# Low halves of the table chunks moved from GpSimd to VectorE in the expert stage, with VectorE's order set by chunk

### Which function is being tuned?

```python
def chunk(xc):                      # 128 tokens
    q = (xc @ wq).reshape(PEER_CHUNK, PEER_HEADS, 2, PEER_HALF)
    s = jnp.einsum('thpd,hpnd->thpn', q, keys)
    s_top, i_top = lax.top_k(s, PEER_TOPK)
    ...
    best_s, best_pos = lax.top_k(cand_s, PEER_TOPK)
    eid = jnp.take_along_axis(cand_i, best_pos, axis=-1)
    w = jax.nn.softmax(best_s.astype(jnp.float32), axis=-1).astype(xc.dtype)
    act = jax.nn.gelu(jnp.einsum('thkd,td->thk', jnp.take(u_tab, eid, axis=0), xc), approximate=False)
    return jnp.einsum('thk,thkd->td', w * act, jnp.take(v_tab, eid, axis=0))
```

### Which lines change?

VectorE makes all low halves of the 192 chunks of the stage (`low_half(n)`, two chunks ahead of TensorE; those that an earlier part of VectorE's program makes already, `LATE`, are skipped). GpSimd's loop of low halves between gathers goes; it issues the gathers alone. `weighed` is split into `product` and `product_low`, and one gathered row (its dot product or accumulation) is put between the two. The positions of the products and the number of gathered rows by chunk (`GATHERED`, still 16 a round) are set anew.

```diff
-        _k = 1 if _n < 4 or _n % 2 else 2
-        if _m == NPARK // 2 and _n < 2:
-            _k = 2 * _n
+        _k = 2 if 4 <= _n < 8 else 1
+        if _m == NPARK // 2 and _n < 4:
+            _k = (0, 1, 1, 2)[_n]
...
-LOW_DVE = LATE + [CH["v", j] for j in range(4 * NPARK, 4 * NG)]
+DENSE = CH["u", 4 * NPARK]
+LOW_DVE = set(LATE) | set(range(DENSE, DENSE + 12 * NPARK))
...
             gather(7)
-            n0 = CH["u", 4 * NPARK]
-            for n in range(12 * NPARK):
-                lows(min(n0 + n + 3, CH["v", 4 * NG - 1] + 2))
-                gather(GATHERED[n] + 6)
             gather(256)
...
-            def weighed(p, j):
+            def product(p, j):
...
                 e.tensor_tensor(vq, vq, wg[i][:, :, 32 * j:32 * j + 32], ALU.mult).then_inc(s["prod"], 1)
+
+            def product_low(p, j):
+                i = p % 2
                 e.wait_ge(s["prodh"], 4 * p + j + 1)
...
-            def low_half(key):
-                c = CH[key]
+            def low_half(n):
+
+                c = DENSE + n
                 r = RING[c]
-                e.wait_ge(s["hi"], r + 1)
...
+                if n < 12 * NPARK and c not in LATE:
+                    e.wait_ge(s["hi"], r + 1)
+                    e.tensor_tensor(Rl[:, r % NRING, :], raw[:, c % NRAW, :], Rh[:, r % NRING, :].bitcast(F32),
+                                    ALU.subtract).then_inc(s["lov"], 1)
...
-            for j in range(4):
-                weighed(0, j)
             for m in range(NPARK):
                 for n in range(12):
-                    if n < 4:
-                        weighed(2 * m + 1, n)
-                    elif n >= 8 and m < NPARK - 1:
-                        weighed(2 * m + 2, n - 8)
-                    if 6 <= n < 10:
-                        low_half(("v", 4 * (NPARK + m) + n - 6))
+                    low_half(12 * m + n + 2)
+                    if m == 0 and n < 8:
+                        now = (1, n - 4) if n >= 4 else None
+                    elif 1 <= n <= 4:
+                        now = (2 * m + 1, n - 1)
+                    else:
+                        now = (2 * m + 2, n - 8) if n >= 8 and m < NPARK - 1 else None
+                    if now:
+                        product(*now)
+                    gathered(GATHERED[12 * m + n] + 1)
+                    if now:
+                        product_low(*now)
                     gathered(GATHERED[12 * m + n + 1])
+                    if m == 0 and n == 3:
+                        for j in range(4):
+                            product(0, j)
+                        for j in range(4):
+                            product_low(0, j)
```

More of the change, by code:

```diff
@@ L2106, in vector_program @@
                                         ALU.is_equal, ALU.mult).then_inc(s["oh"], 1)
-            def weighed(p, j):
+            def product(p, j):
                 i = p % 2
-                v = gt[i][:, j, :]
-                vq = v.rearrange("p (q t) -> p q t", t=32)
+                vq = gt[i][:, j, :].rearrange("p (q t) -> p q t", t=32)
                 if p < 2:
@@ L2124, in weighed @@
                 e.tensor_tensor(vq, vq, wg[i][:, :, 32 * j:32 * j + 32], ALU.mult).then_inc(s["prod"], 1)
+            def product_low(p, j):
+                i = p % 2
                 e.wait_ge(s["prodh"], 4 * p + j + 1)
-                e.tensor_tensor(XGl[:, 4 * i + j, :], v, XGh[:, 4 * i + j, :].bitcast(F32), ALU.subtract
+                e.tensor_tensor(XGl[:, 4 * i + j, :], gt[i][:, j, :], XGh[:, 4 * i + j, :].bitcast(F32), ALU.subtract
                                 ).then_inc(s["prodl"], 1)
-            def low_half(key):
-                c = CH[key]
+            def low_half(n):
+                c = DENSE + n
                 r = RING[c]
-                e.wait_ge(s["hi"], r + 1)
-                e.tensor_tensor(Rl[:, r % NRING, :], raw[:, c % NRAW, :], Rh[:, r % NRING, :].bitcast(F32), ALU.subtract
-                                ).then_inc(s["lov"], 1)
+                if n < 12 * NPARK and c not in LATE:
+                    e.wait_ge(s["hi"], r + 1)
+                    e.tensor_tensor(Rl[:, r % NRING, :], raw[:, c % NRAW, :], Rh[:, r % NRING, :].bitcast(F32),
+                                    ALU.subtract).then_inc(s["lov"], 1)
             taken = 0
```

### What did one profiled run look like?

One profiled execution on the slowest core, in us unless ns is written; L12 is line 12 of the kernel. 1 busy time (PEld: TensorE's weight loads), 2 busy tenths in 40 slices (PEclk: granted clock), 3 DMA queues, 4 the chain that ended last, 5 costly groups with the idle time before them and its releaser, 6 DMA issues.

```text
span 2557.4 us, 31257 instructions
## 1 busy us (share of the span) xinstructions
PE 2327.2 (91%) x11413; PEld 1996.5 (78%) x11413; DVE 1805.9 (71%) x3381; ACT 910.8 (36%) x1510; POOL 1306.3 (51%) x772
## 2 busy tenths in 40 slices
PE   8999989899989999899799999989999995999878
PEld 8777777776878999899688888778878784866557
DVE  0254888865330999999498898988888897544452
ACT  2333333335233444344223333332332323344442
POOL 1421211123524555699488887877777773411111
PEclk9999899899999999999899999999999997987878
DMA  6223222242412454466798898988888872210111
GB/s 257 66 75 123 79 96 86 79 157 71 176 42 75 159 167 152 134 231 248 266 318 315 305 319 313 320 307 312 294 311 312 304 277 90 91 42 33 42 33 42
DMA packets 176471, 454.89 MB, mean 178 GB/s; under 512 B 13376, under 2 KB 80320, under 8 KB 174656
## 3 DMA queue, kind: packets, MB, share of 16 engines
q1 hardware_dynamic: 136240, 292.51, 33.6%
q0 software_dynamic: 36864, 134.23, 14.3%
q10 hardware_dynamic: 3216, 26.15, 2.7%
HBM read 408.80 MB, written 44.04 MB: 177 GB/s over the span
## 4 chain that ended last, share of the span: by engine, by line
DVE 45%; PE 40%; issue 9%; ACT 5%; DMA 1%; POOL 0%; DVEq 0%; ACTq 0%; SPq 0%; POOLq 0%
PE bank L663 9%; PE bank L664 9%; PE bank L665 9%; DVE ga L2155 8%; DVE gt L2124 7%; DVE y L2163 6%; DVE ohB L2105 4%; DVE cout L1827 3%; PE bank L811 2%; ACT XGh L1427 2%; PE bank L731 2%; DVE Rl L2133 2%; PE bank L1069 2%; DVE ohA L2104 1%; PE bank L709 1%
## 5 line engine op out<-in xcount | busy, mean ns | idle before, releaser
L1580 POOL TENSOR_TENSOR Rl<-raw,Rh 128x1024 fp32r<-128x1024 f32 x304 | 793.8, 2617 | 981.2 <-ACT Rh L1136 979.3
L663 PE MATMUL bank<-XAh,Rh 128*128 128x384 f32 (+1 forms) x1472 | 534.8, 363 | 15.0 <-POOL Rl L1580 9.1
L665 PE MATMUL bank<-XAh,Rl 128*128 128x384 f32 (+1 forms) x1472 | 520.7, 354 | 0.0
L664 PE MATMUL bank<-XAl,Rh 128*128 128x384 f32 (+1 forms) x1472 | 520.2, 353 | 0.0
L1136 ACT ACTIVATE Rh<-raw 128x1024 fp32r<-128x1024 f32 x380 | 395.3, 1052 | 125.1 <-DMA raw<-in_v 28.3
L999 PE MATMUL bank<-Rh,XGh 128*128 128x512 f32 x768 | 251.7, 410 | 66.9 <-DVE Rl L2133 58.4
L663 PEld LDWEIGHTS bank<-XAh,Rh 128*128 128x128 f32 x1472 | 279.7, 190 | 34.4 <-POOL Rl L1580 9.5
L664 PEld LDWEIGHTS bank<-XAl,Rh 128*128 128x128 f32 x1472 | 279.7, 190 | 17.9
L665 PEld LDWEIGHTS bank<-XAh,Rl 128*128 128x128 f32 x1472 | 278.5, 189 | 18.7
L1427 ACT ACTIVATE XGh<-gt 128x384 fp32r<-128x384 f32 x128 | 67.2, 525 | 556.1 <-DVE gt L2124 556.1
L1003 PE MATMUL bank<-Rh,XGl 128*128 128x512 f32 x768 | 245.4, 402 | 0.0
(11 more groups left out here) (270 smaller groups left out, 3737.5 us busy)
## 6 DMA issues: line engine op xcount, KB each, us to landing
raw<-in_u SPq DMA_DIRECT2D x128, 512.0 KB, 4.9
raw<-in_v SPq DMA_DIRECT2D x128, 512.0 KB, 4.3
wd<-wb ACTq DMA_DIRECT2D x12, 2048.0 KB, 7.4
wg<-wd SPq DMA_DIRECT2D x30, 768.0 KB
raw<-in_w_mod SPq DMA_DIRECT2D x32, 512.0 KB, 4.0
raw<-in_w_in SPq DMA_DIRECT2D x32, 512.0 KB, 3.4
gd<-pk SPq DMA_DIRECT2D x64, 192.0 KB, 1.9
gt<-gd SPq DMA_DIRECT2D x16, 768.0 KB, 11.0
```

The costliest lines, as they stand in the source:

```text
L663: e.matmul(o, sh, mh, start=first, stop=False)
L664: e.matmul(o, sh, ml, start=False, stop=False)
L665: return e.matmul(o, sl, mh, start=False, stop=last)
L1580: e.tensor_tensor(Rl[:, r % NRING, :], raw[:, n % NRAW, :], Rh[:, r % NRING, :].bitcast(F32), ALU.subtract).then_inc(s["lo"], 1)
```

### How fast was the old version?

| | |
|---|---|
| median of 3 runs | 2560.63 us (2557.82 to 2562.22) |
| profiled execution, its own time | 2559.16 us |
| its span in the profile | 2557.4 us |
| busy over the span: TensorE, VectorE, GpSimd, ScalarE | 2327.2, 1805.9, 1306.3, 910.8 us |
| stretch 1400 to 1600 us: TensorE, VectorE, GpSimd busy | 191.25, 180.47, 163.13 of 200 us |
| the same stretch: granted TensorE clock, DMA share, GB/s | 0.97, 0.89, 313 |
| stage of the change, from VectorE's first product to its last accumulation | 1231.91 to 2120.7 us |

### What was expected?

TensorE was taken to bound the stage, still waiting for VectorE: 58.4 us of waits, a few for GpSimd's and slower matmuls, less some for denser transfers, counted as 60 us: 2560.6 - 60 = about 2500 us, range 2478 to 2536 us.

### Did it help?

The changed kernel took 2459.6 us (median of 4 runs, 2451.68 to 2463.02) against 2561.43 us for the kernel before (4 runs, 2557.82 to 2563.36): ratio 0.96, 95% interval 0.9574 to 0.9625. The profiled execution took 2463.02 us, its span is 2461.2 us.

What follows compares the result with a forecast made beforehand.

Steps and rivals of the forecast that it cites:

- VectorE's account: VectorE's work in the stage: about 265 us of stretch goes, some 155 us of low halves come, about 110 us less net.
- The total of about 730 us: VectorE's work and waits after the change, about 730 us for a stage of 885 us, no longer the limit.
- TensorE's gain: TensorE in the stage: fewer waits for low halves and fewer slower matmuls after them, counted as 60 us in all.
- the 58.4 us that TensorE waited for VectorE's low halves: TensorE's 29 waits in the stage for a low half made by VectorE, 58.4 us that it can win.
- a few for GpSimd's: TensorE's waits in the stage for low halves made by GpSimd, a few us more to win.
- the slower matmuls after a wait: TensorE's matmuls after each wait in the stage run slower; listed among what it can win, with no size given.
- the pace of the matmuls: TensorE's matmul pace in the stage, claimed to stay as it is, like its start; no gain counted.
- denser transfers: Transfers in the stage must run about 7% denser on a DMA share of 0.89 and give some gain back.
- The feared rival: In-order VectorE passes late transfers to TensorE: 0.5 us more per 192 chunks, less half the gain, about 2625 us; slower 0.07.

### Why was the prediction right in its direction and too small?

**The main cause.** GpSimd's 127 subtractions made VectorE stand still, for 266 us in the stage, and the low halves that VectorE makes (`Rl`, what a table chunk leaves over its high half) then reached TensorE late: TensorE waited 58.4 us for them, and 4.7 us with the subtractions gone. The kernel went from 2561.43 to 2459.6 us, 102 us. With all low halves on VectorE but VectorE's old order from the second round on, it took 2469.09 us, against 2559.78 us for the kernel before, measured again: 91 us come without the new order of the later rounds. With the change in place and 128 useless subtractions put back on GpSimd, it took 2537.8 us (one run), 78 us more than without them.

**VectorE's account was right.** The prediction said that the subtractions stretch VectorE's operations by about 265 us in the stage and that some 155 us of low halves come on top. Measured: 128 us on the products (of activations and weights), 45 on their low halves, 52 on the dot products of gathered rows and 41 on their accumulations (1620 to 1301 ns) went, 266 us; 125 more low halves at 1.23 us came, 154 us. VectorE makes three times as many low halves and is busy for 162 of 200 us instead of 180. The total of about 730 us that the prediction gave VectorE doesn't follow from its terms; VectorE was busy for 652.8 of 795 us, where it had been busy for 778.8 of 885. As forecast, VectorE waited less for `XGh` (ScalarE's high half of a product): 42.7 us instead of 102.6. In its place it waited 88.5 us for activations that ScalarE hands on from TensorE, by then the engine that set the pace. The reason for the stretch is visible in the timeline: a product of 0.55 us that began within a subtraction of GpSimd ended 0.42 us after that subtraction's end, in the kernel before (2.74 us long) and with the useless subtractions (2.19 us) alike.

The Trainium skill's page "SBUF — State Buffer", section "SBUF: two separate sides", describes VectorE and GpSimd as sharing one pair of ports under an exclusive lock: a VectorE operation with two inputs in SBUF and a GpSimd operation that reads SBUF exclude each other, and the one that starts first holds the pair to its end. The traces agree for VectorE's operations against GpSimd's subtractions: with an end 0.42 us after the subtraction's in both, they show waiting to the other's end, not a shared rate.

**The step that failed is TensorE's gain.** The prediction counted the 58.4 us that TensorE waited for VectorE's low halves, and a few for GpSimd's; it named the slower matmuls after a wait without pricing them, held that the pace of the matmuls stays, let denser transfers take some back, and came to 60 us. The slower matmuls were worth another 30 us, and the transfers took nothing back. Measured (the v and u chunks are those of the two expert tables):

| | before | after | us |
|---|---|---|---|
| TensorE idle before the stage's dense matmuls | 72.6 | 10.9 | -61.7 |
| matmuls of the v chunks, busy | 742.4 | 712.4 | -30.0 |
| TensorE's wait behind the stage for rows that VectorE normalizes | 25.7 | 19.2 | -6.5 |
| sum | | | -98.2 |
| span | 2557.4 | 2461.2 | -96.2 |

The first line is what was forecast. The second was in effect left at nothing. After a wait of 2.20 us TensorE's clock was granted at 0.50 (1.2 GHz of 2.4), and pairs of matmuls took 1.05 us instead of 0.62 for some microseconds; the stretch 1400 to 1600 us had a mean clock of 0.97 with waits and 1.00 without, and over the stage the missing clock times the time comes to an estimated 31 us before and 3 us after. The wait of 2.20 us thus cost about 1.8 times its length: 2.20 us of idling and, by the granted clock of the next 6 us, an estimated 1.7 us of slow matmuls. With only the order changed TensorE was still idle for 55.9 us, and from 1235 us to the stage's last matmul it was busy for 803.4 us, where it had been for 814.2 before and 781.7 in the changed kernel: 10.8 of 32.5 us came back. (The v chunks' matmuls alone took 718.6 us there, 23.8 less, but those of the u chunks became longer, 345 ns in their first line against 336, at a clock of 0.85 up to 1300 us.) From 1300 us on its clock stood at 0.99 to 1.00 although it kept waiting. That kernel's waits for VectorE's low halves were 22 of 1.2 us on average, where the kernel before had 29 of 2.0 us. With the useless subtractions there were 39 of 1.3 us, 48.8 us in all, and from 1300 us on the clock was 0.98 to 1.00 again. That the shorter waits are why the clock held is the likely reading; no run here varied the length of a wait alone. The third line is VectorE's: its last accumulation ended at 2120.7 us, 1 us after TensorE's last matmul, and now ends before it, at 2021.8 against 2027.4 us. The prediction had no term for it.

**The transfers gave nothing back.** From 1400 to 1600 us they run at 345 GB/s instead of 313, at a share of 0.95 instead of 0.89. ScalarE, which makes the high halves, did wait for them, 215 us for raw chunks (121.0 for v, 94.2 for u) against 38 us (28.3 and 10.1) before, but the buffers hid it: TensorE was busy for all 200 us of the stretch.

**The feared rival didn't come.** VectorE, which works in its written order, was to pass late transfers straight to TensorE, for about 2625 us. It waited 13.3 us for gathered rows in the whole stage, and TensorE 4.7 us for its low halves.

**What the order is worth** depends on who limits. With GpSimd's subtractions kept, so that VectorE limits the stage, the new order alone gave 31 us (2559.78 to 2528.37): VectorE's wait for `XGh` fell from 102.6 to 22.2 us. On top of the move of the low halves, where TensorE limits, it gives about 10 us: 4.4 us less idle time in the stage and 5.5 us in the wait behind it (24.7 to 19.2 us).

### What carries over to other kernels?

Look at the durations of one operation, alone and under GpSimd's arithmetic, before splitting elementwise work between VectorE and GpSimd: here each 2.7 us subtraction on GpSimd cost VectorE about 2.1 us, more than the 1.2 us for which VectorE does it itself. Price TensorE's waits with the slow matmuls behind them, read from the clock of short stretches and from the summed duration of one group before and after. Ask of a new order which engine sets the pace: here VectorE's was worth 31 us while VectorE set it, and about 10 us once TensorE did.

### What did the runs show that I had not expected?

GpSimd's gathers did no such harm: an indirect DMA issue of 1.98 us ran beside a dot product of 1.22 us, and with gathers alone on GpSimd the 128 dot products took 1218 ns on average. And the transfers of this stage had room: at a DMA share of 0.89 and 313 GB/s they looked nearly full, yet the changed kernel moved 327 to 375 GB/s in each 100 us from 1300 to 2000 us, and TensorE was never idle there.
